# Decoder trunk on eight cores: the projections' tile order rearranged, and the sample rows' work moved from steps 1-5 to steps 6-10

**Profile.** The page is one execution under the profiler, slowest core; times in us unless marked ns, Lnnn a source line. Parts: engine busy times, 40 slices in busy tenths (PEclk is TensorE's granted clock), DMA queues, the critical chain, the costliest instruction groups (busy, mean ns, idle before and its releaser), DMA issues.

```text
span 1711.8 us, 37086 instructions; the slowest of 8 cores (1689.1 to 1711.8 us)
## 1 busy us (share of the span) xinstructions
PE 1297.1 (76%) x11744; PEld 726.2 (42%) x11744; DVE 837.9 (49%) x2171; ACT 856.7 (50%) x1540; POOL 416.4 (24%) x556
## 2 busy tenths in 40 slices
PE   1779879756879998767157798797668899977775
PEld 0335434423335554555133354444233455545653
DVE  2456765556445542343024676665574554423432
ACT  2345344234658996444024453432346789963442
POOL 7644454412000000102013445535120000011110
PEclk9989899868889999897567998998688999998877
DMA  8936345659463223849934252355584622238484
GB/s 161 171 84 145 97 88 116 116 123 161 114 121 105 76 70 87 135 89 175 168 68 106 67 149 93 103 117 109 118 167 120 146 80 88 70 81 161 74 137 70
DMA packets 140291, 193.63 MB, mean 113 GB/s; under 512 B 49856, under 2 KB 115322, under 8 KB 133290
## 3 DMA queue, kind: packets, MB, share of 16 engines
q0 software_dynamic: 29888, 75.59, 28.0%
q1 hardware_dynamic: 110218, 115.67, 25.0%
HBM read 225.23 MB, written 51.31 MB: 162 GB/s over the span
## 4 chain that ended last, share of the span: by engine, by line
PE 59%; DMA 11%; DVE 11%; issue 8%; ACT 4%; POOL 4%; SPq 3%; DVEq 0%; another core or an unknown queue 0%; ACTq 0%; POOLq 0%
PE ps L783 10%; PE ps L1812 6%; PE ps L1767 6%; PE ps L1781 6%; PE ps L865 6%; DMA arena<-cache_slc,arena 4%; PE ps L2149 4%; PE ps L2130 3%; DMA arena<-qT_d 3%; PE ps L1762 2%; PE ps L1769 2%; PE ps L795 2%; SPq L1668 2%; PE ps L788 1%; DMA y_p<-arena 1%
## 5 line engine op out<-in xcount | busy, mean ns | idle before, releaser
L1859 ACT ACTIVATE arena<-ps 128x512 bf16<-128x512 f32 (+8 forms) x788 | 434.7, 597 | 144.0 <-PE ps L1749 62.9
L1812 PEld LDWEIGHTS ps<-VX,arena 128*128 128x128 bf16 x2896 | 164.4, 98 | 180.7 <-issue 127.9
L1812 PE MATMUL ps<-VX,arena 128*128 128x65 bf16 x2896 | 207.8, 195 | 8.5 <-ACT arena L1859 4.9
L1767 PE MATMUL ps<-arena,KA 128*128 128x512 bf16 x544 | 203.9, 379 | 0.1
L783 PE MATMUL ps<-arena 128*128 128x512 bf16 x896 | 202.1, 384 | 0.0
L865 PE MATMUL ps<-arena 128*128 128x512 bf16 (+2 forms) x768 | 155.0, 359 | 12.5 <-SPq L242 6.2
L1781 PE MATMUL ps<-arena 128*128 128x512 bf16 x512 | 160.2, 386 | 3.8 <-DVE arena L1977 2.4
L783 PEld LDWEIGHTS ps<-arena 128*128 128x128 bf16 x896 | 86.8, 99 | 109.6 <-issue 13.4
L865 PEld LDWEIGHTS ps<-arena 128*128 128x128 bf16 x768 | 75.0, 99 | 87.2 <-issue 20.4
L2066 POOL DMA_INDIRECT KT<-cache_cmp,IDX x4 | 3.8, 960 | 373.7 <-PE ps L1812 356.5
L2130 PE MATMUL ps<-identb,arena 128*128 128x128 bf16 x896 | 71.9, 248 | 29.8 <-ACT arena L2227 17.2
(11 more groups left out here) (368 smaller groups left out, 2319.0 us busy)
## 6 DMA issues: line engine op xcount, KB each, us to landing
stage<-xp SPq DMA_DIRECT2D x16, 512.0 KB, 8.0
arena<-qT_d SPq DMA_DIRECT2D x128, 64.0 KB, 3.6
arena<-xp SPq DMA_DIRECT2D x16, 512.0 KB, 5.6
x<-arena SPq DMA_DIRECT2D x16, 512.0 KB, 2.7
stage<-x SPq DMA_DIRECT2D x16, 512.0 KB, 5.3
arena<-x SPq DMA_DIRECT2D x16, 512.0 KB, 4.7
y_p<-arena SPq DMA_DIRECT2D x16, 512.0 KB, 2.7
win_s<-cache_win SPq DMA_DIRECT2D x32, 255.0 KB, 4.6
```

The source lines that it names most:

```text
L1767: i = e.matmul(b[:], P.KA[:, g, keys], P.QA[qt % 3][g].rearrange("p a b -> p (a b)"), start=True, stop=mask is None)
L1812: i = e.matmul(bank[:, h4 * 65:(h4 + 1) * 65], pt[:, h4 * 128:(h4 + 1) * 128], P.VX[:, kt, 1 if kind == 'w' else 0, g, :], start=first and ...
L1859: e.activation(P.PT[C_PT[u]][0:rows, :], P.PS[C_BANK[u]][0:rows, :], AF.Exp, scale=0.125).then_inc(a.s, a.up((l, 'exp') + u))
```

**Starting point.**

| | us |
|---|---|
| median of 3 executions | 1719.96 |
| lowest, highest | 1714.89, 1735.97 |
| the profiled execution's time | 1713.33 |
| its span (first to last instruction, slowest core) | 1711.8 |
| spans of its cores | 1689.1 to 1711.8 |
| PE / DVE / ACT / POOL busy, share of the span | 76% / 49% / 50% / 24% |

**Reference program.**

```python
h = rmsnorm(x, w_norm)                       # one norm factor for each token
a_val, a_gate, z_a, b_in, z_b, q, kv, gate, z_c = split(h @ w_in)
q = rope(rmsnorm(q)); k = rope(rmsnorm(k))   # per head; "rotation"
glu = a_val * sigmoid(a_gate)
y_a = pointwise(silu(layernorm(depthwise_conv31(glu))))
# pooling: trailing sums over 2/4/8/16 tokens / count, minus the token, then a matmul per group
y_b = einsum(trailing_mean(b_in) - b_in, w_pool) * pool_scale
o = gate0 * compressed_attn + gate1 * selected_attn(top 8 blocks) + gate2 * window_attn
x = x + concat(y_a * silu(z_a), y_b * silu(z_b), o * silu(z_c)) @ w_out
```

**Modification.** Stage A:

```diff
 A_SLOTS = (
-    [(0, 'ag', 0), (0, 'av', 0), (0, 'ag', 1), (0, 'av', 1)],
+    [(-1, 'pl', 0), (-1, 'pl', 1), (0, 'ag', 0), (0, 'av', 0), (0, 'ag', 1), (0, 'av', 1)],
     [(-1, 'rs', 0), (0, 'bi', 0), (0, 'bi', 1), (0, 'zc', 0), (0, 'zc', 1)],
-    [(-1, 'pw', 0), (-1, 'pw', 1), (-1, 'pl', 0), (-1, 'pl', 1), (0, 'cv', 0), (0, 'za', 0), (0, 'za', 1)],
+    [(-1, 'pw', 0), (-1, 'pw', 1), (0, 'cv', 0), (0, 'za', 0), (0, 'za', 1)],
@@ sp_phase_a
         sp_a_load(e, P, l, t + 6)
+        if t % BT == 1:
+            sp_a_taps(e, P, l, b)
...
-        if t % BT == 0:
-            sp_a_taps(e, P, l, b)
@@ pool_phase_a
-        elif tt == 1:
+        if tt in (1, 2):
+            e.wait_ge(P.dve_a.s, P.dve_a.at((l, 'rope', t)))
+        if tt == 1:
             pool_a_sums(e, P, l, b, 0)
@@ dve_phase_a
+def a_kept(t):
+
+    return [it for it in a_items(t) if it[1] in ('av', 'mean', 'sq')] if t >= 0 else []
+    dve_a_h(e, P, l, 4)
     for t in range(NT):
-        dve_a_h(e, P, l, t + 4)
...
+        for it in a_kept(t - 1):
+            dve_a_group(e, P, l, it)
...
         dve_a_norm(e, P, l, t)
+        dve_a_h(e, P, l, t + 5)
...
-            if it[1] != 'cv' and it not in early:
+            if it[1] == 's0':
                 dve_a_group(e, P, l, it)
```

Stage C:

```diff
+ROWS_AT = 6
-    if 1 <= qt <= 5:
-        out.append((qt, 'd', qt - 1))
+    if ROWS_AT <= qt < ROWS_AT + 5:
+        out.append((qt, 'd', qt - ROWS_AT))
@@ pool_sample_rows
-    for n in range(ROW_ONCE):
-        pool_gather(e, P, l, 0, n)
+    pool_gather(e, P, l, 0, 0)
...
+    for n in range(1, ROW_ONCE):
+        at = ROWS_AT + 1 + n
+        e.wait_ge(P.pe_c2.s, P.pe_c2.at((l, 'sc', at, 'w', 1, at)))
+        pool_gather(e, P, l, 0, n)
...
     for G in range(2):
+        at = ROWS_AT + 6 + G
+        e.wait_ge(P.pe_c2.s, P.pe_c2.at((l, 'sc', at, 'w', 1, at)))
         pool_window(e, P, l, G)
@@ sp_c_rows: loads szc and mix only; no wait for out_x
+def sp_c_x(e, P, l, qt):
+    ...
+    if qt >= 2:
         e.wait_ge(P.out_x[pb].s, P.out_x[pb].at((l, qt - 2)))
+    e.dma_start(out=P.XTc[pb], in_=x_rows(P.D, l, qt)).then_inc(g.s, g.dma((l, qt)))
@@ sp_phase_c
-    sp_sample_state(e, P, l)
+    sp_c_x(e, P, l, 0)
     for qt in range(1, NT + 1):
         sp_c_queries(e, P, l, qt + 2)
+        sp_c_rows(e, P, l, qt + 1)
+        sp_c_x(e, P, l, qt)
         sp_c_store(e, P, l, qt - 1)
-        sp_c_rows(e, P, l, qt + 1)
-        if qt == 8:
+        if qt == ROWS_AT - 2:
+            sp_sample_state(e, P, l)
+        if qt == ROWS_AT + 6:
             sp_sample_rows(e, P, l)
```

More of the change, by code:

```diff
@@ L1293, in dve_phase_a @@
             dve_s0_sums(e, P, l)
+    for it in a_kept(NT - 1):
+        dve_a_group(e, P, l, it)
     dve_a_keys(e, P, l, NT - 1)
@@ L1680, in sp_c_rows @@
         e.wait_ge(P.pe_c2.s, P.pe_c2.at((l, 'sc', qt - 2, 'y', 1)))
+    e.dma_start(out=P.SZCt[pb], in_=D['szc_d'][:, :, cols]).then_inc(g.s, g.dma())
+    e.dma_start(out=P.MIXt[pb][:, 0:4, :], in_=D['mix_d'][:, :, cols]).then_inc(g.s, g.dma((l, qt)))
+def sp_c_x(e, P, l, qt):
+    if qt >= NT:
+        return
+    pb = qt % 2
+    g = P.c_x[pb]
+    if qt >= 2:
         e.wait_ge(P.out_x[pb].s, P.out_x[pb].at((l, qt - 2)))
-    e.dma_start(out=P.SZCt[pb], in_=D['szc_d'][:, :, cols]).then_inc(g.s, g.dma())
-    e.dma_start(out=P.MIXt[pb][:, 0:4, :], in_=D['mix_d'][:, :, cols]).then_inc(g.s, g.dma())
-    e.dma_start(out=P.XTc[pb], in_=x_rows(D, l, qt)).then_inc(g.s, g.dma((l, qt)))
+    e.dma_start(out=P.XTc[pb], in_=x_rows(P.D, l, qt)).then_inc(g.s, g.dma((l, qt)))
 def sp_c_store(e, P, l, qt):
@@ L1982, in dve_c_rows_sum @@
     XT = P.XTc[qt % 2]
+    e.wait_ge(P.c_x[qt % 2].s, P.c_x[qt % 2].at((l, qt)))
     for nb in range(2):
@@ L2004, in dve_phase_c @@
         dve_c_spread(e, P, l, qt + 1)
-        if 1 <= qt <= 5:
-            dve_c_rows(e, P, l, P.PS[C_BANK[(qt, 'd', qt - 1)]], qt - 1)
+        if ROWS_AT <= qt < ROWS_AT + 5:
+            k = qt - ROWS_AT
+            dve_c_rows(e, P, l, P.PS[C_BANK[(qt, 'd', k)]], k)
 def sp_sample_load(e, P, l):
@@ L2721, in place_signals @@
     P.tap_move = [P.sig('tap_move%d' % i) for i in range(2)]
+    P.c_x = [P.sig('c_x%d' % i) for i in range(2)]
     P.out_x = [P.sig('out_x%d' % i) for i in range(2)]
```

**After the run.** The edit saved 2.7% of the run time.

| | before | after |
|---|---|---|
| median, us | 1717.74 (4 runs) | 1670.25 (4 runs) |
| the profiled execution, us | 1713.33 | 1672.61 |
| its span, us | 1711.8 | 1671.1 |
| ratio of the times, with 95% interval | | 0.9731 [0.9707, 0.9755] |

The change takes about 46 us, 2.7%. The forecast was 1654 (1651 by the sum, 62 less than the profiled execution before, and 3 for the median), with a range of 1628 to 1690: the time lies in the range, 16 us above the forecast. That miss is what is left of two of opposite sign, one in each stage.

A forecast was written before the change was run, and what follows sets the result against it. PE was held by waits for x's norm in stage A and queries in stage C, with lower clock behind. Savings of 28.4 and 34 made 62.4 off 1713.33: 1651, given as 1654 for a median, range 1628 to 1690.

The forecast's parts named there:

- The middle blocks' laying out: Stage A, blocks 1 and 2: tiles of 14.0, 13.8, 11.7 and 17.5 us, sum 57.0, saving 7.1 and 8.2.
- tile 0 of the middle block: Stage A, first tile of blocks 1 and 2: 14.0 us, with PE waiting about 1.1 for a bank.
- rival 1: Stage A gives nothing: late second sums and waits at the mean eat the gain; 28 back, 1682 us; chance 0.15.
- Block 0: Stage A's first block: 2.5 us longer, as tile 5's x norm moves in front of tile 0's rotation.
- Block 3: Stage A's last block: no x norm ahead of it, loses part of its stalls, 1.7 us shorter.
- the clock stays up if no wait passes 1.65 by much: Stage A: PE waits near 1.65 us cost no clock; 1.5 us a block allowed as loss in the range.
- stage A's term: Stage A, both layers: 14.2 us saved a layer (15.0 + 1.7 - 2.5), 28.4 in all.
- What goes: Stage C: query waits of 28.7 and 20.3 us, 49.0 together, plus 8 of lower clock: 57 saved.
- the row pieces' stall: Stage C: PE's 3.9 us wait at L1762 moves from step 2 to step 7, its size unchanged.
- What comes: Stage C, head of step 6: query wait of 9.6 us behind state loads, 1.8 for clock; 11.4 a layer, 23 in all.
- Rival 2: Stage C: slack in steps 5 and 6 hides the state loads, so the 23 us do not come: 1631; chance 0.12.
- rival 3: Stage C, steps 8 to 13: gathers make queries late, 8.5 us a step, 102 in all: 1753; chance 0.05.

The follow-up runs named there:

- Experiment 3: Changed kernel, but POOL scales the pooling weights at the start of tile 4's work instead of its end: 1649.78 us, 0.9654 of the kernel before.
- experiment 7: Changed kernel, but x's norm for tile 5 is done behind the rotation and the taps' table in tile 0: 1654.22 us, 0.9670 of the kernel before.
- experiment 4: Changed kernel, but the 27 state loads are issued ahead of stage C's loop, before step 1: 1651.92 us, 0.9666 of the kernel before.
- experiment 1: Kernel before with only the stage A part of the change: 1710.19 us, 0.9988 [0.9954, 1.0022] of the kernel before.
- experiment 8: Changed kernel without POOL's wait for the rotation in front of its sums: 1676.07 us, 0.9797 of the kernel before.
- Experiment 5: Changed kernel, but gathers 1 to 4 follow gather 0 at once in steps 6 and 7: 1691.39 us, 0.9901 of the kernel before.
- 3 to 7: Also takes in the changed kernel with SP's old order in a step, store before the loads: 1671.41 us, 0.9774 of the kernel before.

**Why the prediction was right or wrong.**

- **The middle blocks' laying out was right where its inputs were.** Tiles 5, 6 and 7 begin at 996.16, 1009.97 and 1021.69, tile 8 at 1038.89: 13.8, 11.7 and 17.2 us, where I had 13.8, 11.7 and 17.5. The second sums start 13.7 after tile 6's start and take 8.05 (L1051 to L1074 above; I took 8.0), POOL's power is ready 13.4 into tile 7 (13.3), and PE waits 1.9 at the mean (2.4). Block 2 took 56.6 (57.0); in layer 0 it took 58.7.
- **Block 1 was wrong: 65.7 for 57.0.** The step that failed is tile 0 of the middle block ("14.0 us, of which PE waits about 1.1"): it took 22.9 in tile 4. I costed the moved `pl` by its products and the bank only and left out its other input, the scaled weights, which POOL makes at the end of its own tile 4. Experiment 3 shows it: with the weights earlier the block takes 57.6. The excess of 8.9 is the wait of 6.6, 1.7 for tile 4's q and 1.3 for the groups at the lower clock, less 0.7, as the wait of 1.1 that I had in this tile is covered by the longer one.
- **One sign of being wrong came with it**: "blocks of 60 us and more" stood there for rival 1, and block 1 is one, but by the weights and not by the sums.
- **Block 0 was right in size** (+1.7 for +2.5), in part by luck. Two of its late pieces came where I put them: `bi`, 3.7 us later in its tile than before (4.3), and the mean, with a wait of 3.4 (5). The wait of 4.5 before tile 3's q is not in my sum, and the clock behind these waits was lost too, and experiment 7 shows that one part of the edit, tile 5's norm ahead of the rotation, costs about 10 us in the two layers together. I had its delay at 4.3 a layer and let tile 2 give it back; it is not given back. What made up for it in block 0 are the waits at L747 that are gone, 7.0 in tile 2 and 3.1 in tile 3.
- **Block 3 was wrong in sign** (+2.4 for -1.7). Its first q products took 6.41 instead of 4.73 behind a wait of 1.83, and its `pl` waited 1.3 for DVE (L1230). I had taken "the clock stays up if no wait passes 1.65 by much" as no loss in the sum and 1.5 us a block in the range; in the trace of experiment 4 the same products take 4.73 behind 1.84, and the block 63.0, so 1.7 of the 2.4 differs from one execution to the next. At the block's end, a wait of 4.36 at L759 is gone, but PE waits 2.33 there and 2.92 before the last `rs` (L1262), where it had 1.10.
- **So stage A's term, 28.4, was 5.9 on core 7, and alone it was too small to measure** (experiment 1). That is most of rival 1's price without its mechanism: the second sums ended when I said, and the waits at the mean were no longer than I said. POOL's wait for the rotation was a good edit: taking it away costs 11 us (experiment 8).
- **Stage C's mechanism was right and one term of its size was off.** What goes was 57 in my sum. The gain measured, 44.7, and the price of the new wait measured by experiment 4, 14.7, make 59.4, and 3.6 of these are the row pieces' stall below, so 56 against 57. What comes was 23 in my sum and 14.7 in fact: waits of 8.2 and 5.1 instead of 9.6, and nearly no clock lost behind them (0.99 over the stretch). The state loads held the queue for 15.5 us and not 17.0. So the wait of 8 to 13 that I had named for each layer came in layer 0 alone. Rival 2 (state loads hidden) did not come.
- **Gathers do not meet queries** (rival 3): one a step is hidden, as forecast, with no query wait in steps 8 to 14. Experiment 5 shows the other side: together they cost 22 us of stage C, with SP's slow issues ahead of the late queries.
- **The row pieces' stall** moved to step 7, as forecast, and shrank from 3.9 to 2.1; I had called it unchanged.

The two misses, 22.5 us less in stage A and 10.7 more in stage C, come to 11.8 of the 15 by which core 7's gain (1711.8 - 1664.5 = 47.3) stayed under the 62.4 forecast; the last 3 lie in its stretches between and behind these marks. That the forecast came within 16 us is luck in this sense: the misses had opposite signs. The range would have held with either alone (1654 + 22.5 = 1676, 1654 - 10.7 = 1643), since it was made to take in rival 1.

**What to carry to other kernels.**

When a product is moved earlier in an order, list all that it reads, with when each input is made, and not only the bank that it writes: the dear input here was one that is made once a layer and had never been late. An engine in order that has a wide set of loads to issue (15.5 us for 27) delays whatever stands behind them by the whole issue time; put such a set where the next consumer is furthest off, here before the loop. And price a stall of PE with the clock behind it: in the traces of the changed kernel a wait of 1.8 to 6.6 us brought, where the clock fell, another 1.3 to 2.9 on the products behind it.

**What the runs showed of the hardware.**

**Waits of the same length left the clock at different levels.** Behind 1.89 us (1038.06) the 24 q products took 4.73, behind 1.83 us (1094.66) 6.41 in the same execution. The same instructions behind the same wait went both ways too, each core 7 of layer 1: at the start of block 2 the wait was 1.89 or 1.90 in eight traces (the changed kernel twice and experiments 1 and 3 to 7), and the products took 4.73 in seven and 6.41 in one (the second run of the changed kernel, above); at the start of block 3 they took 4.73 behind 1.84 in experiment 4 and 6.41 behind 1.84 in experiment 7. The granted clock's two levels are 1.2 and 2.4 GHz; the length of the wait by itself did not decide between them. That is 1.7 us which a forecast from such rows cannot settle.

**Four `tensor_scalar` of DVE took 5.56 us beside GpSimd's memsets, and 0.87 without.** It happened on core 3, the slowest. DVE of core 3, end of stage A in layer 0, then POOL and PE of the same stretch:

```profile
329.10 0.42 DVE L1190 COPY arena<-ps 128x512 bf16<-128x512 bf16 x1 [4.86 <-DMA qT_d<-arena]
...
330.20 5.56 DVE L1262 TENSOR_SCALAR arena<-identf,arena 128x128 f32<-128x128 f32 x4
```

```profile
330.19 2.65 POOL L1476 MEMSET arena<- 64x3072 bf16 x1
332.96 2.65 POOL L1478 MEMSET arena<- 64x3072 bf16 x1
```

```profile
335.91 2.05 PE L811 MATMUL ps<-arena,onesf 128*128 128x128 f32 x8 [10.41 <-DVE arena L1262]
```

On core 7 DVE waited 1.50 for that DMA instead of 4.86, and its L1262 ran at 323.11, ahead of the memsets, in 0.87 us for the four. So 3.4 us more of a late DMA became 10.4 us of waiting on PE, against 0.9 for the same wait on core 7. By the Trainium skill (SBUF — State Buffer, Who interferes with whom), `tensor_scalar` can run in a mode that takes the port pair shared with GpSimd, and "Whoever issues first gets the shared pair for the whole instruction"; the trace agrees for the first two of the four: the memset began 0.01 us ahead of them, and they ended at 332.99, 0.15 us behind it. The other two ended 0.15 us behind the second memset, though one of them is recorded as starting 0.05 us ahead of it, so for these the trace does not bear out the order. The memsets took 2.65 each on both cores. No run moved the memsets, so that their cost to the whole time is argued from this one execution.
